# Three fp32r products instead of one fp32 product in the projections of a mixing stage, with the split activations kept on chip for the stage behind it

## The edit

The activations are split into hi and lo once, at the end of stage 1, and both parts stay on chip through stages 2 and 3; the norm works in place in hT, and in stage 2 the freed room of hT holds other tiles (qd, kd, eb, oT, the convolution's result of one head). In stage 2 every product with w_in (z, q, k, g, v and the convolution's) is three fp32r matmuls per slice and piece. Weights come in blocks of 128 columns through two raw buffers, each split by ACT, then by DVE. Stage 3 no longer splits hT. The gate's small product with w_gk, the GLA steps and the later stages are as before.

```diff
 stage 1
+            norm.wait_done(act)
+            for k in range(KD):
+                nc.scalar.activation(g.hx[0][:, k, :], xT[:, k, :], ACT.Copy).then_inc(h_hi, 1)
...
+            dve.wait_ge(xT_out, 16)
             norm.dve(dve)
...
+            for k in range(KD):
+                dve.wait_ge(h_hi, k + 1)
+                nc.vector.tensor_tensor(g.hx[1][:, k, :], xT[:, k, :], g.hx[0][:, k, :].bitcast(F32),
+                                        ALU.subtract).then_inc(h_lo, 1)
 stage 2, SyncE
+            def weights(n, split, col):
+                sp.wait_ge(w_lo, split)
+                sp.sem_inc(wr_go, 1)
+                sp.dma_start(wr[n % 2][:], w_in[:, :, bass.ds(col, P)]).then_inc(wr_in[n % 2], 16)
+            weights(0, 0, C_Q)
+            weights(1, 0, C_K)
...
 stage 2, TensorE
+                for n, (wi, xi) in enumerate(TERMS):
+                    mm = nc.tensor.matmul(g.acc[slot][:, i, 0:w], ws[1 - slot][wi][:, k, :], g.hx[xi][:, k, s:s + w],
+                                          start=(k == 0 and n == 0), stop=(k == KD - 1 and n == 2))
...
+                        for q, (xi, wi) in enumerate(TERMS):
+                            mm = nc.tensor.matmul(g.side[t // 2 % 2][0:n, (t % 2) * DV:(t % 2 + 1) * DV], g.hx[xi][:, k, s:s + n],
+                                                  wv[wi][:, k, :], start=(k == 0 and q == 0), stop=(k == KD - 1 and q == 2))
 stage 2, ScalarE
+            def split(i, dst, landed, used):
+                act.wait_ge(wr_in[i % 2], landed)
+                act.wait_ge(*used)
+                nc.scalar.activation(dst, wr[i % 2][:], ACT.Copy).then_inc(w_hi, 1)
+            split(0, ws[0][0][:], 16, (prod, PROD0 - 1))
+            split(1, ws[1][0][:], 16, (prod, PROD0 - 1))
...
                 for kind, x, y in events:
...
+                    if kind == "block":
+                        block(5 + x, 8 + x)
 stage 2, VectorE
+            for i in range(2):
+                dve.wait_ge(w_hi, i + 1)
+                V.tensor_tensor(ws[i][1][:], wr[i][:], ws[i][0][:].bitcast(F32), ALU.subtract).then_inc(w_lo, 1)
             dve.wait_ge(prod, PROD0)
             for d, s in zip(flat2(zT[:]), slot2(g.acc[0][0:RANK])):
                 x = V.tensor_copy(d, s)
...
+                def block(m):
+                    dve.wait_ge(w_hi, h * NW + (m + 1))
+                    V.tensor_tensor(ws[m % 2][1][:], wr[m % 2][:], ws[m % 2][0][:].bitcast(F32), ALU.subtract).then_inc(w_lo, 1)
 stage 3
             for q in range(KD // 2):
-                sp.wait_ge(x_lo, 2 * q + 2)
                 sp.dma_start(g.hT[:, 2 * q:2 * q + 2, :], g.yc_d[2 * q:2 * q + 2].rearrange("k p t -> p k t")).then_inc(yc_in[q], 16)
...
             weights(0, 0)
             for k in range(KD):
-                split(hx, 0, k)
-            for k in range(KD):
-                split(bx, 1, k)
+                split(bx, 0, k)
             weights(1, 0)
```

More of the change, by code:

```diff
@@ L178, in build @@
             g.lastT = sm("lastT", [P, KD, 18])
[L179 to L183, removed]
+            with ExitStack() as dense:
+                sd = maker(dense)
+                g.hx = [sd(f"h_{x}", [P, KD, T], F32R) for x in ("hi", "lo")]
                 stage1(g)
                 stage2(g)
-            stage3(g)
+                stage3(g)
             g.h2T = sm("h2T", [P, KD, T])
@@ L276, in stage1 @@
         xin = [sb(f"xin{i}", [P, D]) for i in range(2)]
-        xT = sb("xT", [P, KD, T])
+        xT = g.hT
+        slab = [sb(f"slab{i}", [P, KD, SW]) for i in range(2)]
+        modrow = sb("modrow", [NB + 1, 6 * D])
         csig = sb("csig", [P, (NB + 1) * KD])
@@ L281, in stage1 @@
         rst = sb("rst1", [P, T])
-        modrow = g.ycT[0:NB + 1].rearrange("p k t -> p (k t)")
         const0 = sem("const0")
@@ L301, in stage1 @@
         xT_out = sem("xT_out")
-        norm = Norm(g, "n1", 0, xT, g.hT, sq, rst)
+        h_hi, h_lo = sem("h_hi1"), sem("h_lo1")
+        norm = Norm(g, "n1", 0, xT, xT, sq, rst)
         xp, xs = a["x_prompt"], a["x_sample"]
@@ L332, in ada @@
                     sp.wait_ge(ada_mm[u], i + 1)
-                    sp.dma_start(g.slab[u][:], w[:, :, bass.ds(i * (2 * SW) + u * SW, SW)]).then_inc(ada_in[u], 16)
+                    sp.dma_start(slab[u][:], w[:, :, bass.ds(i * (2 * SW) + u * SW, SW)]).then_inc(ada_in[u], 16)
             with sp.Fori(0, NT // 2) as i:
@@ L372, in ada @@
                     for k in range(KD):
-                        mm = nc.tensor.matmul(g.side[u][0:NB + 1, 0:SW], cact[:, k, :], g.slab[u][:, k, :],
+                        mm = nc.tensor.matmul(g.side[u][0:NB + 1, 0:SW], cact[:, k, :], slab[u][:, k, :],
                                               start=(k == 0), stop=(k == KD - 1))
@@ L482, in stage2 @@
     NBL = 12
+    NW = 12
+    TERMS = ((0, 0), (0, 1), (1, 0))
     with ExitStack() as st:
@@ L485, in stage2 @@
         wz = sb("wz", [P, KD, RANK])
+        wz_hi = sb("wz_hi", [P, KD, RANK], F32R)
+        wz_lo = sb("wz_lo", [P, KD, RANK], F32R)
         wgk = sb("wgk", [RANK, DK])
+        qd, kd, eb, rmask = (g.hT[:, i, :] for i in (0, 1, 2, 5))
+        oT = g.hT[:, 3:5, :]
+        ycT = g.hT[:, 6:8, :]
         zT = sb("zT", [RANK, T])
-        qd = sb("qd", [P, T])
-        kd = sb("kd", [P, T])
-        eb = sb("eb", [P, T])
+        wr = [sb(f"win{i}", [P, KD, P]) for i in range(2)]
+        ws = [[sb(f"wi{i}{x}", [P, KD, P], F32R) for x in ("hi", "lo")] for i in range(2)]
+        wv = [sb(f"wv{x}", [P, KD, DV], F32R) for x in ("hi", "lo")]
+        ogT = sb("ogT", [P, 2, T])
         t1 = sb("t1", [P, T + 18])
         t2 = sb("t2", [P, T + 18])
-        oT = sb("oT", [P, 2, T])
         kendT = sb("kendT", [P, NT + 1, DK])
@@ L499, in stage2 @@
         scm = sb("scm", [P, P])
-        rmask = sb("rmask", [P, T])
         maskp = sb("maskp", [P, P])
@@ L511, in stage2 @@
         zT_ready = sem("zT_ready")
-        slab_in = [sem(f"slab_in{i}") for i in range(2)]
+        wr_in = [sem(f"wr_in{i}") for i in range(2)]
+        w_hi, w_lo = sem("w_hi2"), sem("w_lo2")
+        wz_split = sem("wz_split")
         wgk_in, s0_in = sem("wgk_in"), sem("s0_in")
@@ L519, in stage2 @@
         side_done = sem("side_done")
+        v_used, kept = sem("v_used"), sem("kept")
+        og_go, wr_go = sem("og_go"), sem("wr_go")
         side_free = sem("side_free")
@@ L534, in stage2 @@
         s_out = sem("s_out")
-        kept_out = sem("kept_out")
+        yc_out, og_out = sem("yc_out"), sem("og_out")
         s_kept = sem("s_kept")
@@ L542, in _ @@
             pool.sem_inc(s_kept, 1)
-            pool.memset(rmask[:], 1.0).then_inc(consts0, 1)
+            pool.sem_inc(kept, 1)
+            pool.memset(rmask, 1.0).then_inc(consts0, 1)
             pool.memset(maskp[:], 1.0).then_inc(consts0, 1)
@@ L570, in _ @@
                 pool.wait_ge(free[0], h * 6 + 7)
-                pool.dma_start(g.yc_d[bass.ds(h * 2, 2)].rearrange("k p t -> p k t"), g.ycT[:, bass.ds(h * 2, 2), :]).then_inc(kept_out, 16)
+                pool.dma_start(g.yc_d[bass.ds(h * 2, 2)].rearrange("k p t -> p k t"), ycT).then_inc(yc_out, 16)
                 pool.wait_ge(gla_v, h * NSTEP + (NSTEP + 1))
@@ L577, in _ @@
                 pool.wait_ge(og_done, h + 2)
-                pool.dma_start(g.og_d[bass.ds(h * 2, 2)].rearrange("k p t -> p k t"), g.ogT[:, bass.ds(h * 2, 2), :]).then_inc(kept_out, 16)
-            pool.wait_ge(kept_out, 32 * HEADS)
+                pool.sem_inc(og_go, 1)
+                pool.dma_start(g.og_d[bass.ds(h * 2, 2)].rearrange("k p t -> p k t"), ogT[:]).then_inc(og_out, 16)
+                pool.wait_ge(yc_out, h * 16 + 16)
+                pool.wait_ge(og_out, h * 16 + 16)
+                pool.sem_inc(kept, 1)
             pool.wait_ge(y_zero, 16 * HEADS)
@@ L584, in _ @@
             sp.dma_start(wz[:], w_in[:, :, C_Z:C_Z + RANK]).then_inc(z_in, 16)
-            with sp.Fori(0, HEADS) as h:
[L586 to L595, removed]
+            def weights(n, split, col):
[4 more added lines that the diff above has]
+            weights(1, 0, C_K)
+            with sp.Fori(0, HEADS) as h:
+                if True:
+                    sp.wait_ge(prod, h * NBL + (PROD0 - 4))
+                    sp.dma_start(wgk[:], a["w_gk"][0][:, bass.ds(h * DK, DK)]).then_inc(wgk_in, 16)
+                for n, col in enumerate((h * DV + C_G, h * DV + (C_G + P), h * DV + C_V, h * DV + (C_V + P))):
+                    weights(n, h * NW + (n + 1), col)
                 sp.wait_ge(s_kept, h + 1)
@@ L598, in _ @@
                 for j in range(2):
[L599 to L603, removed]
+                    for i, c in enumerate((C_C, C_H, C_B)):
+                        weights(3 * j + i, h * NW + (5 + 3 * j + i), h * (2 * P) + (c + j * P))
+                weights(0, h * NW + (NW - 1), h * DK + (C_Q + DK))
+                weights(1, h * NW + NW, h * DK + (C_K + DK))
         @blk.tensor
@@ L608, in _, with product @@
             pe.wait_ge(z_in, 16)
```

(141 more changed lines are left out.)

## The program it belongs to

```
h = _rmsnorm(x, norm1_w) * (1.0 + sc1) + sh1
b_gate, c_gate, h_conv, q, k, v, g, z, u_a, u_b = _split_cols(h @ w_in)
log_a = log_sigmoid(z @ w_gk + b_gk) / 16
o, S  = _gla_chunked(q * DK**-0.5, k, v, log_a, s0)      # 4 heads, in chunks of 64 tokens
y_a   = (b_gate * conv3_causal(c_gate * h_conv)) @ w_out_conv
y_b   = (_rmsnorm(o, gla_norm_w) * silu(g)) @ w_out_gla
mix   = (sigmoid(u_a) * y_a + sigmoid(u_b) * y_b) @ w_o
```

## Where the time went without the edit

| | |
|---|---|
| time, median of 3 runs (lowest to highest) | 3071.46 us (3065.26 to 3073.62) |
| span of the profiled execution | 3074.3 us |
| stage 2 with its start, about 150 to 1152 us, in the profile | some 1000 us |
| TensorE (PE) busy in 422 to 654 us, the second head | 227.15 of 232 us |
| VectorE (DVE) and ScalarE (ACT) busy in the same stretch | 53.94 and 22.45 us |
| granted TensorE clock there | 0.95 of full speed |

### Profiler output for the unedited kernel

The page is one execution under the profiler, slowest core; times in us unless marked ns, Lnnn a source line. Parts: engine busy times, 40 slices in busy tenths (PEclk is TensorE's granted clock), DMA queues, the critical chain, the costliest instruction groups (busy, mean ns, idle before and its releaser), DMA issues. The chain is left out here.

```text
span 3074.3 us, 39394 instructions
## 1 busy us (share of the span) xinstructions
PE 2641.6 (86%) x12012; PEld 2023.1 (66%) x12013; DVE 1311.5 (43%) x1657; ACT 913.9 (30%) x1021; POOL 324.1 (11%) x293
## 2 busy tenths in 40 slices
PE   8779999989999976999999684899999899999700
PEld 2247657657657646999998552687777777887600
DVE  1211131131131233122231852766777776657368
ACT  0210020020010003222121300665676666556300
POOL 0000000000000000000000036111111111111055
PEclk9989999989989987999999797899999999999855
DMA  7541051042133103123121302998999998869388
GB/s 267 179 165 42 21 188 41 21 153 68 31 103 106 21 30 115 41 57 84 43 76 50 118 3 87 334 327 286 318 347 355 354 324 314 301 230 325 114 315 286
DMA packets 331513, 510.05 MB, mean 166 GB/s; under 512 B 15324, under 2 KB 259398, under 8 KB 331448
## 3 DMA queue, kind: packets, MB, share of 16 engines
q1 hardware_dynamic: 279256, 323.34, 33.0%
q0 software_dynamic: 38080, 134.41, 11.8%
q10 hardware_dynamic: 14112, 51.39, 4.6%
HBM read 391.47 MB, written 117.62 MB: 166 GB/s over the span
## 5 line engine op out<-in xcount | busy, mean ns | idle before, releaser
L620 PE MATMUL acc<-hT,slab 128*128 128x384 f32 (+1 forms) x1920 | 633.8, 484 | 11.1 <-DMA slab<-w_in 11.1
L620 PEld LDWEIGHTS acc<-hT,slab 128*128 128x128 f32 x1920 | 365.3, 196 | 242.9 <-issue 46.3
L1799 DVE TENSOR_TENSOR wgul<-raw,wguh 128x1536 fp32r<-128x1536 f32 (+1 forms) x192 | 296.2, 1578 | 93.5 <-ACT wguh L1723 91.3
L1723 ACT ACTIVATE wguh<-raw 128x1536 fp32r<-128x1536 f32 (+1 forms) x192 | 244.1, 1336 | 94.7 <-issue 57.8
L1624 POOL DMA_INDIRECT xg<-h_d,idx x98 | 143.3, 1462 | 815.0 <-PE acc L1645 804.2
L1650 PE MATMUL side<-wguh,xe1l 128*128 x392 | 162.7, 415 | 12.7 <-issue 11.2
L1650 PE MATMUL side<-wguh,xe0l 128*128 x392 | 164.9, 421 | 7.4 <-DVE wgul L1799 7.4
L765 ACT ACTIVATE oT<-side 128x256 f32<-128x256 f32 (+1 forms) x36 | 13.4, 371 | 501.4 <-PE side L682 455.9
L1806 DVE TENSOR_TENSOR wdl<-rawd,wdh 128x2048 fp32r<-128x2048 f32 x64 | 146.5, 2290 | 28.1 <-ACT wdh L1729 26.8
L1651 PE MATMUL side<-wgul,xe0h 128*128 x392 | 155.9, 398 | 0.0
L1652 PE MATMUL side<-wguh,xe0h 128*128 x392 | 155.9, 398 | 0.0
(11 more groups left out here) (323 smaller groups left out, 4454.7 us busy)
## 6 DMA issues: line engine op xcount, KB each, us to landing
raw<-we_gate SPq DMA_DIRECT2D x64, 1024.0 KB, 6.7
raw<-we_up SPq DMA_DIRECT2D x64, 1024.0 KB, 10.8
rawd<-we_down SPq DMA_DIRECT2D x64, 1024.0 KB, 6.8
y_d<-ys ACTq DMA_DIRECT2D x98, 512.0 KB, 4.9
y_d<-zero POOLq DMA_DIRECT2D x4, 8192.0 KB, 27.1
slab<-w_ada SPq DMA_DIRECT2D x16, 1536.0 KB, 7.5
slab<-w_in SPq DMA_DIRECT2D x48, 512.0 KB, 10.9
wr<-w_in SPq DMA_DIRECT2D x16, 512.0 KB, 6.9
```

The lines of the kernel that those rows point to most:

```text
L620: return nc.tensor.matmul(g.acc[slot][:, i, 0:n], w[:, k, col:col + P], g.hT[:, k, s:s + n], start=(k == 0), stop=(k == KD - 1))
L1723: A(wgu[0][:, p, lo:hi, :], raw[p][:, lo:hi, :], ACT.Copy).then_inc(gu_hi, 1)
L1799: V.tensor_tensor(wgu[1][:, p, lo:hi, :], raw[p][:, lo:hi, :], wgu[0][:, p, lo:hi, :].bitcast(F32), ALU.subtract).then_inc(gu_lo, 1)
```

## Timing with the edit

The kernel now needs 3.1% less time.

The kernel after takes 2976.95 us (median of 4 runs, 2973.32 to 2979.83) against 3070.64 us before: a ratio of 0.9693, 95% interval 0.9674 to 0.9711. It is 94 us faster; 141 us were forecast, and the time lies above the stated range (2898 to 2962 us). The profiled execution after spans 2973.9 us, 100.4 us less than the one before, so single rows can be compared to some microseconds.

A forecast was written before the change was run, and what follows sets the result against it. TensorE was taken to bound stage 2. The terms 126 + 24 + 4 - 10 + 8 + 9 - 16 - 4 gave 141 us less, 2930 us, with a range of 2898 to 2962 us.

The forecast's parts named there:

- the price of a product on TensorE: Stage 2: three fp32r terms instead of fp32 save 3.16 us on each of 40 products, 126 us.
- The values: Stage 2: 31.39 us a head in fp32 becomes an estimated 25.4 us, 24 us less over four heads.
- the split of the activations: End of stage 1: fully exposed, 8.10 us on ScalarE and one more VectorE step, costing 10 us.
- waits at every product boundary: Stage 2, GLA steps: a 1.22 us VectorE split at each boundary adds 4 us a head, 16 us.
- From the end of stage 1 to the first product: Start of stage 2: 8 us of waiting saved and about 4 us from the z product.
- The wait for the weights: Start of stage 2: first product needs one block instead of three; 8 us saved of 11.07 us of waiting.
- The z product: Start of stage 2: gives back about 4 us.
- The ends of the heads: Stage 2: 4 us of added time at the ends of heads.
- Stage 3: Its start: second block no longer waits behind two sets of splits; about 9 us go.
- the way to a slower kernel named in the forecast: Stage 2: late loads and splits make TensorE wait, say 5 us before each of 40 products: about 3130 us; slower, chance 0.02.

## Review

### Why the prediction was right in direction and wrong in size

**The main cause of the gain is the price of a product on TensorE, and that was forecast.** At full clock a product of 128 columns costs 12.00 us as three fp32r matmuls and 14.63 us as one fp32 matmul. With all else of the change kept and only the matmuls of stage 2 put back to fp32 (on the hi parts alone), the kernel took 3102.9 us against 2977.0 us: 126 us hang on them, and without them the change would be a loss of 1.2% against before.

**The price itself was too high: the first step that failed.** The forecast set four fp32 products of 60.63 us against two fp32r blocks 12.00 us apart and took 3.16 us off each of 40 products, 126 us. But the 60.63 us began behind a wait: the first of the four products took 16.6 us at a mean granted clock of 0.89, the other three 14.63 us each at 1.00, while the 12.00 us were all at full clock. The fp32r products begin at a lower clock just the same (14.0 us at 0.85 for the first, then 12.00 us each at 1.00). At full clock on both sides it is 2.63 us a product, 105 us for 40: that term was 21 us too large. The values, scaled by columns from rows at full clock, were nearly right in price: 25.77 us measured in three heads, 25.4 us forecast. In the third head they took 28.44 us, with a wait of 2.3 us for VectorE. The Trainium skill, "FP8 and Floating Point Precision", section TensorE Precision Notes, has true fp32 make four passes through the array. The trace agrees: 14.63 us for 24 matmuls of together 8704 columns are 1.68 ns a column, and four columns at 2.4 GHz are 1.67 ns.

**A wait was missed in stage 1: the second step that failed, a term of some 17 us put at nothing.** The forecast counted the split of the activations there (10 us; 8.11 us on ScalarE and a last VectorE step, as forecast) and nothing else. But the norm now writes over x, and x must first have been stored. SyncE reaches that store only at 121 us, behind the loads of w_ada, and it lands 18 us later; then reciprocal and scaling, 16.7 us, run in the open instead of under matmuls. With the norm given a tile of its own the kernel took 2954.3 us, 22.7 us less than the 2977.0 us after, and the first product started 16.3 us earlier. The diff shows the new wait in one line; the forecast did not ask when the store is issued. Without this wait the time would lie inside the stated range although the price was too high.

**The new waits in stage 2 cost somewhat less than forecast, and came as one wait in each head; nearly half of what that wait costs is the clock.** 16 us were forecast as waits at every product boundary. There is one of 3.3 us in each head, behind the convolution's taps, where 5 us of VectorE work with the new weight split at its end stand between two GLA steps. The matmuls behind it then run at half the clock for a while. With taps and split laid one by one between the GLA steps the wait is gone, the clock stays at 1.00 there, and the kernel took 2952.3 us, 24.7 us less. Not all of that is new. Before the change the same place had a wait of 1.27 us in every head, and in two of the four the GLA part took 133.5 us instead of 128.6 us at a mean clock of 0.95 instead of 0.99. So the new loss is smaller: by 2.63 us a product the part should have gained 63 us, and it gained 51.1, some 12 us less; with the matmuls put back to fp32 under the new splits it took 533.6 us against 524.1 us before, 9.5 us more. That this comes near 16 us is luck: the forecast had neither the one long run of work nor the clock. The Trainium skill, "TensorE: Matmul & The Clock Gate", section HAM oscillation, describes such a pattern, waits (there for DMA) that throttle the array again and again; here 0.50 in the 4 us behind the wait shows it.

**The rest was right or nearly so.** From the end of stage 1 to the first product it took 10.0 us less (29.2 instead of 39.2 us, from the first weight load on SyncE's queue, at 149.3 and 177.4 us, on); 12 us had been forecast. The wait for the weights went as forecast: from the end of the z product to the first product of the heads it is 6.3 us instead of 14.9, 8.6 us less, 8 forecast. The z product, put at 4 us less without a working, took 14.0 instead of 16.1 us, as its first 5 us ran at a clock of 0.50. The ends of the heads cost nothing of the 4 us set aside for them. Stage 3 took 9.2 us less (9 forecast); it no longer splits the activations. Loads and splits of the weights hold up the products by one wait of 1.6 us in the third head alone: the way to a slower kernel named in the forecast did not come.

**The sum.** Stage 1 and the start of stage 2 came out 20 us worse than forecast; the products, the GLA and the ends of heads 13 us (21 us from the price, less 4 us of waits and 4 us at the ends of heads that did not come); the values 4.5 us; 4 us lie behind the mixer, unexplained. Together these are 41 us, the distance between the 141 us forecast and the 100.4 us of the profiled execution.

### What to carry to other kernels

A price of a matmul for a sum is read from start to start in a stretch with a granted clock of 1.00, on both sides of the comparison; a long run that starts behind a wait carries its slow start with it. When a change reuses a tile in place, ask who still has to read the old content and when that reader's DMA gets its turn in its queue, not only how long it takes. An engine that is mostly idle can still hold TensorE by one long run of work between two short steps that TensorE needs; laying that run between the steps gained 24.7 us here without leaving anything out.

### What the runs showed of the hardware that was not expected

Three fp32r matmuls are not three quarters of an fp32 matmul in time, as three passes against four would be: 12.00 of 14.63 us, 82%. A matmul in fp32r with a mean of 362.7 columns starts every 166.7 ns (72 in 12.00 us), 15.6 ns above the 151.1 ns that its columns take at 2.4 GHz, whereas the two records of an fp32 matmul take 304.7 ns each (144 in 43.88 us), 2.5 ns above the 302.2 ns of 2 x 362.7 columns. The three terms pay the 15.6 ns three times for each piece, and it takes over a quarter of the gain that the passes alone would give (3.66 us a product; 2.63 us are left).

A wait of TensorE of 3.3 us cost 6 us: 15.1 us passed between two score steps (531.49 and 546.60 us) where the next pair needs 9.0 us. A wait of 1.3 us at the same place, in the kernel before, was followed by the lower clock in two heads out of four: in the second head the eight matmul records that otherwise take 2.63 us took 4.31 us (lines of its TensorE timeline).

```profile
568.05 0.48 PE L673 MATMUL side<-scm,v 128*128 128x128 f32 x2 [1.26 <-DVE scm L853]
...
569.71 4.31 PE L620 MATMUL acc<-hT,slab 128*128 128x320 f32 x8
...
581.79 2.63 PE L620 MATMUL acc<-hT,slab 128*128 128x320 f32 x8
```
